# A prefetch distance of two tiles for the modulation weights of a two-block transformer kernel

## What was changed

`AHEAD` is added to the number of `w_ada` tiles that are loaded at the start. All later stations load as many tiles as before, so each load is of the tile that is two further on than the one before; the multiplications stay where they were. The number of buffers (`ADA` = 4) is not changed.

```diff
     assert total == ada.per * len(ada.blocks) and done == len(ada.blocks)
-    AHEAD = 0
+    AHEAD = 2
```

## The computation

```python
def _layer(x, c_act, pos, w_ada, b_ada, ...):
    ada = (c_act @ w_ada + b_ada)[:, None, :]
    sh1, sc1, gt1, sh2, sc2, gt2 = jnp.split(ada, 6, axis=-1)
    h = _rms(x, g_norm1) * (1 + sc1) + sh1
    proj = h @ w_in
    ...  # latent attention, stick-breaking attention
    x = x + gt1 * (merged @ w_out)
    h2 = _rms(x, g_norm2) * (1 + sc2) + sh2
    gate, up = jnp.split(h2 @ w_ffn_in, 2, axis=-1)
    return x + gt2 * ((jax.nn.silu(gate) * up) @ w_ffn_out)
```

## Baseline

| | |
|---|---|
| time, median of 3 runs | 2884.1 us (2882.58 to 2885.13) |
| profiled execution: time | 2884.1 us |
| profiled execution: span | 2882.3 us |
| TensorE matmul, busy | 2647.9 us (92%) |
| TensorE weight load, busy | 2192.6 us (76%) |
| VectorE, busy | 1700.6 us (59%) |
| ScalarE, busy | 1173.5 us (41%) |
| read from HBM | 555.60 MB, 193 GB/s over the span |
| TensorE idle before a matmul of L435, ended by `w_lo` of L404 (44 to 1100 us) | 44.5 us, 26 times |

### Profiler output for the unedited kernel

The page is one execution under the profiler, slowest core; times in us unless marked ns, Lnnn a source line. Parts: engine busy times, 40 slices in busy tenths (PEclk is TensorE's granted clock), DMA queues, the critical chain, the costliest instruction groups (busy, mean ns, idle before and its releaser), DMA issues.

```text
span 2882.3 us, 33630 instructions
## 1 busy us (share of the span) xinstructions
PE 2647.9 (92%) x12265; PEld 2192.6 (76%) x12265; DVE 1700.6 (59%) x2218; ACT 1173.5 (41%) x1467; POOL 0.2 (0%) x4
## 2 busy tenths in 40 slices
PE   3999996959979999999999799668999999999998
PEld 2778885747768888888888688657788888888886
DVE  6777886776866765545445444556554554554444
ACT  2433334323334444444334444324454444444443
POOL 0000000000000000000000000000000000000000
PEclk9999998978999999999999999779999999999999
DMA  7888893735848876666555766100366666665654
GB/s 267 298 266 263 291 308 104 277 97 190 305 141 284 284 219 189 190 189 200 193 194 186 213 192 194 51 1 1 110 198 190 190 189 189 189 189 183 195 192 160
DMA packets 298308, 559.32 MB, mean 194 GB/s; under 512 B 22656, under 2 KB 43472, under 8 KB 297552
## 3 DMA queue, kind: packets, MB, share of 16 engines
q1 hardware_dynamic: 287152, 545.86, 59.6%
q10 hardware_dynamic: 11040, 11.92, 1.2%
HBM read 555.60 MB, written 2.11 MB: 193 GB/s over the span
## 4 chain that ended last, share of the span: by engine, by line
PE 65%; DVE 3%; ACT 1%; ACTq 1%; issue 1%; DVEq 0%
PE ps L435 60%; PE ps L1308 1%; PE ps L1775 0%; PE ps L1926 0%; PE ps L470 0%; PE ps L1955 0%; ACTq L1541 0%; DVE nst L1971 0%; DVE xc L1644 0%; DVE pb L1986 0%; PE ps L1929 0%; PE ps L1937 0%; PE ps L1611 0%; PE ps L552 0%; PE ps L1957 0%
## 5 line engine op out<-in xcount | busy, mean ns | idle before, releaser
L404 DVE TENSOR_TENSOR w_lo<-raw,w_hi 128x1024 fp32r<-128x1024 f32 x846 | 1035.1, 1224 | 950.4 <-PE ps L435 902.5
L375 ACT ACTIVATE w_hi<-raw 128x1024 fp32r<-128x1024 f32 x846 | 894.8, 1062 | 1249.1 <-PE ps L435 629.4
L435 PE MATMUL ps<-w_hi,xt_hi 128*128 128x512 f32 x2496 | 984.2, 394 | 43.3 <-DVE w_lo L404 43.1
L435 PE MATMUL ps<-w_hi,xt_lo 128*128 128x512 f32 x2496 | 975.4, 391 | 0.0
L435 PE MATMUL ps<-w_lo,xt_hi 128*128 128x512 f32 x2496 | 975.1, 391 | 0.0
L435 PEld LDWEIGHTS ps<-w_hi,xt_hi 128*128 128x128 f32 x2496 | 470.6, 189 | 149.8 <-issue 42.8
L435 PEld LDWEIGHTS ps<-w_hi,xt_lo 128*128 128x128 f32 x2496 | 470.6, 189 | 99.5
L435 PEld LDWEIGHTS ps<-w_lo,xt_hi 128*128 128x128 f32 x2496 | 471.0, 189 | 95.0
L435 PE MATMUL ps<-w_hi,ht_hi 128*128 128x512 f32 x704 | 274.6, 390 | 0.0
L435 PE MATMUL ps<-w_hi,ht_lo 128*128 128x512 f32 x704 | 274.0, 389 | 0.0
L435 PE MATMUL ps<-w_lo,ht_hi 128*128 128x512 f32 x704 | 273.9, 389 | 0.0
(11 more groups left out here) (344 smaller groups left out, 1622.0 us busy)
## 6 DMA issues: line engine op xcount, KB each, us to landing
raw<-in_w_in SPq DMA_DIRECT2D x208, 512.0 KB, 4.5
raw<-in_w_ffn_in SPq DMA_DIRECT2D x176, 512.0 KB, 3.8
ada_raw<-in_w_ada SPq DMA_DIRECT2D x144, 512.0 KB, 5.4
raw<-in_w_ffn_out SPq DMA_DIRECT2D x88, 512.0 KB, 4.3
raw<-in_w_gate SPq DMA_DIRECT2D x88, 512.0 KB, 3.7
raw<-in_w_up SPq DMA_DIRECT2D x88, 512.0 KB, 4.3
raw<-in_w_down SPq DMA_DIRECT2D x88, 512.0 KB, 3.6
raw<-in_w_out SPq DMA_DIRECT2D x64, 512.0 KB, 4.5
```

What stands on the lines that cost most here:

```text
L375: act.activation(w_hi[:, w % HI, :, :], raw[:, w % RAW, :, :], ACT.Copy).then_inc(hi_ready, 1)
L404: dve.tensor_tensor(w_lo[:, w % LO, :, :], raw[:, w % RAW, :, :], w_hi[:, w % HI, :, :].bitcast(F32), ALU.subtract).then_inc(raw_used, 1)
L435: mm = pe.matmul(bank[t][:, :], g.lhs(part, g.k0 + 2 * s + k, t), weights[:, k, :], start=(s == 0 and k == 0 and n3 == 0), stop=(s == g.S ...
```

## Forecast, written ahead of the run

It took TensorE as the bound while slots come in time, 2.66 us a slot, and the load loop as the limit before 110 us. Terms of +45, +38, +18 and +35 made +136 us, less 10: 3010 us, between 2955 and 3065.

## Timing with the edit

The kernel now needs 4.9% more time.

The changed kernel takes 3023.2 us (median of 4 runs, 3010.9 to 3028.7), before 2883.3 us: a ratio of 1.0488, 95% interval 1.0446 to 1.0530. It is slower by some 140 us, and its profiled execution has a span of 3014.7 us, 132.4 us more than before.

A forecast was written before the change was run, and what follows sets the result against it.

The forecast's parts named there:

- the first stretch runs in a loop: First 12 slots, 1.5 `w_ada` tiles each: the loop spans one slot, 8.3 us instead of about 4.5, +45 us.
- 26 slots at one `w_ada` tile each: Slots with one tile each: the loop spans two slots, 4.15 us a slot instead of 2.7, +38 us.
- 78 slots at two `w_ada` tiles for three slots: Slots with two tiles for three: the loop spans three slots, 2.9 us a slot instead of 2.66, +18 us.
- +35 us for the products behind the attentions and the output projection: Later large products: one figure for all of them, +35 us, with 8.7 us for a loop with wide tiles.
- The 10 us taken off: Whole kernel: transfers land sooner on emptier queues, so 10 us come off the added +136 us.
- a lower granted clock in the starved stretches: Starved stretches: a lower clock, 0.89 in the first already before the change, would add time; no size given.
- The way in which the time would not have risen: VectorE mostly has the later multiplication done and slots land in time: 2884 us; chances 0.02 same, 0.02 faster.

## Looking back

### Why the prediction was right, and where its terms were off

The main cause: the change makes each `w_ada` load wait for a multiplication two tiles later, and the weight slots of the large products stand behind those loads in the same in-order queue. A slot is the 128 x 1024 piece of weights that SyncE loads, ScalarE copies, VectorE subtracts and TensorE multiplies. Tightening that wait by two tiles in the kernel before, with no load moved, took 3020.0 us, against 3023.2 for the change and 2883 before; some 7 us of that loss come with waits for late `w_ada` tiles in the stick-breaking attention, which the change does not have. So the loss is the wait's, not the order of the transfers'.

- That the first stretch runs in a loop (slot load, copy, subtraction, multiplication, next load), and that the change shortens it from two slots a turn to one: right. In its first 12 slots the changed kernel issues a slot every 8.1 to 8.7 us, from the second on, where the kernel before issues two in 8.1 to 9.7 us. The stretch grew from 50.03 to 93.94 us, +43.9; +45 was forecast. The forecast took 8.3 us a slot against 4.5 before; measured were 93.94 / 12 = 7.83 (eleven turns of 8.18 on average and a last one of 3.92) against 50.03 / 12 = 4.17.
- That 26 slots at one `w_ada` tile each fall to two slots a turn, 4.15 instead of 2.7 us: right for the kernel after, where 14 of them take 58.17 / 14 = 4.16 us each and 12 take 49.54 / 12 = 4.13. They had taken 2.79 and 2.90 before, so the term is +33.8 and not +38.
- That 78 slots at two `w_ada` tiles for three slots lose little, three slots a turn, 2.9 instead of 2.66 us: +18 forecast, 5.1 + 12.8 = 17.9 measured. The match is in part luck: the first 30 take 2.94 us each against 2.77 before, those ahead of the stick-breaking attention 3.12 against 2.86, so the paces were off by up to 0.2 us and the errors cancel.
- The step that was mis-sized most: +35 us for the products behind the attentions and the output projection. The product behind the stick-breaking attention added 13.0 us, the query product 4.8, the key and value product 6.2 and the output projection 21.3, 45.3 in all; the product behind the latent attention, at one tile for two slots, took 1.2 us less. The output projection is the largest, 131.57 us against 110.27, and one turn of its loop shows VectorE's other work in it. SyncE and VectorE in the changed kernel, start us and us:

```profile
847.08 0.47 SPq L356 DMA_DIRECT2D raw<-in_w_out  x1
...
857.85 0.37 SPq L290 DMA_DIRECT2D ada_raw<-in_w_ada  x1
858.27 0.47 SPq L356 DMA_DIRECT2D raw<-in_w_out  x1
```

```profile
852.75 1.23 DVE L404 TENSOR_TENSOR w_lo<-raw,w_hi 128x1024 fp32r<-128x1024 f32 x1 [1.02 <-ACT w_hi L375]
853.89 1.28 DVE L1161 TENSOR_TENSOR proj<-ps,proj 128x512 f32<-128x512 f32 x2
855.21 1.29 DVE L1166 TENSOR_TENSOR proj<-proj 128x512 f32<-128x512 f32 x2
856.42 0.74 DVE L311 SCALAR_TENSOR_TENSOR acc<-ada_raw,ccol,acc 128x512 f32<-128x512 f32 x1
857.08 0.74 DVE L311 SCALAR_TENSOR_TENSOR acc_odd<-ada_raw,ccol,acc_odd 128x512 f32<-128x512 f32 x1
```

  The slot issued at 847.08 is subtracted at 852.75, and the multiplication that the queue waits for at 857.85 stands behind four instructions that evacuate the product before, 856.42 - 853.89 = 2.53 us. The Trainium skill's page "PSUM — Partial Sum Buffer", section "Engine vs sequencer instructions", has VectorE's queue as strictly first in, first out; these rows agree, as the tile of that multiplication had landed at 841.69. The turn, of two slots, took 858.27 - 847.08 = 11.19 us, where the forecast gave a loop with wide tiles (512 columns) a fixed 8.7. How much of the 21.3 us comes from such work, no run shows, and as the forecast has one figure for all these products, it can't be told which of them it had too small.
- The 10 us taken off because transfers land sooner on emptier queues: `w_ada` tiles do land sooner (3.9 against 5.4 us), but the first 12 slots came out only 1.1 us below their term. What did come off, 7.5 us, was in the latent attention, at a higher granted clock; that it fills the place of the 10 is luck.
- That a lower granted clock in the starved stretches would add time: it fell, to 0.70 in the first 12 slots from 0.90, and TensorE's modelled busy time rose there from 37.78 to 57.24 us, out of 93.94. No added time can be put down to it in this stretch: its 7.83 us a slot are below the 8.3 forecast without it.
- The way in which the time would not have risen, VectorE having the later multiplication done when the queue comes to it, holds only where tiles are sparse: 64 slots of the first feed-forward, at one tile for two slots, took 179.65 us against 179.68.

Three changes to the changed kernel mark the mechanism's edges. With one tile ahead in place of two it took 2896.5 us, since the loop then still reaches two slots at the densest stage and three at the next. With six buffers for the 384-column tiles, so that their loads wait as far back as they did, the first 32 slots took 111.79 us, as before the change (113.78), and the kernel 2942.9. With each slot load issued ahead of the tile loads that had stood before it, it took 2886.4 us, though every tile load waited for the same multiplication. These totals are flattered in part by the latent attention, which in the profiled executions took 8.1 us less than before with one tile ahead, 9.3 less with the slot load first, 1.5 less with six buffers, and 7.5 less in the change itself. The forecast of 3010 us, for a measured 3023.2, is thus right in its mechanism and in its largest term; of its other terms one was some 4 us too large, the one for the later products some 9 too small, and one right in part by luck.

### What to carry to other kernels

Loading further ahead into the same number of buffers makes each load wait for a later consumer; in an in-order queue everything behind that load waits too (2883 us became 3023 here). Before moving a load, find the loop it closes (issue, landing, consumer, release, next issue), divide its length by the units of work it spans, and compare that with the pace of the engine that should be the bound: here 8.1 us over two slots, then over one, against 2.66 us. Add buffers with the distance, or put the loads that the critical engine needs ahead of those with the tighter wait; here the first brought the first 32 slots back to 111.79 us (113.78 before), and the second the kernel to 2886.4.

### What was not expected of the hardware

The latent attention ran at two paces. From the copy of `kT` on VectorE to the first subtraction behind the attention, the kernel before took 40.5 us and the one with six buffers 40.5, all others 32.7. The windows of that stretch, before and then after:

```profile
640.00:681.00 41.00, 36.95 (x153) 25.82 (x152) 25.63 (x70) 14.17 (x46) 0.00 (x0) 0.79 0.36 116
```

```profile
758.00:791.00 33.00, 29.78 (x157) 21.12 (x156) 25.46 (x70) 13.34 (x45) 0.00 (x0) 1.00 0.55 176
```

The same work, with a mean granted clock of 0.79 in one and 1.00 in the other, that is, part of the stretch at 1.2 and the rest at 2.4 GHz against all of it at 2.4. Ahead of it TensorE had been busy about as little in both: 14.42 of the 39 us from 718 to 757 us after, 13.27 of the 39 us from 606 to 645 before. What decides it was not tried. It means that some 8 us of the difference between two of these kernels can be the clock's, so the two small losses (2896.5 and 2886.4 us against 2883) are larger in their slots than in the total: in the profiled executions one tile ahead cost 10.7 us in the first 12 slots alone and the total rose by 12.6. Two of 14 later executions of the kernel before took 2869.5 and 2869.6 us and the others 2880 to 2886; whether this stretch ran at the faster pace in those two, no trace shows.
